# Turning the residual rows by four sets of 32 rows instead of two sets of 64

### What does this kernel compute?

```python
# first block, per layer
x = layer_norm(ALPHA * x + mix, ln_mix_g[layer], ln_mix_b[layer])
x = layer_norm(ALPHA * x + swiglu(x, ffn_w_in[layer], ffn_w_out[layer]),
               ln_ffn_g[layer], ln_ffn_b[layer])
# second block, per layer
m = hybrid_mixer(rmsnorm(h, mix_pre_norm[l]), w_in[l], ...)
h = h + rmsnorm(m, mix_post_norm[l])
f = swiglu_2(rmsnorm(h, ffn_pre_norm[l]), w_gate[l], w_up[l], w_down[l])
h = h + rmsnorm(f, ffn_post_norm[l])
```

### What does the change do?

`turn_x` turns four sets of 32 rows, each into a bank of its own (tb banks 0 to 3), in place of two sets of 64 rows into two banks for each half. Tile t and half h choose the columns in those banks. ScalarE waits until both halves of a tile are turned; it copies each half in two pieces (sets 0 and 1 from banks 0 and 1, sets 2 and 3 from banks 2 and 3), and for the second half it waits before each piece for VectorE's subtraction of the first half's piece on the same banks. VectorE subtracts by the same pieces. The semaphore counts follow. The first turn of the kernel (`turn_half`) stays as it was.

```diff
--- before.py
+++ after.py
@@ -378,7 +378,8 @@
         silu_done, glu_done = sem("silu_done"), sem("glu_done")
         h_turned, h_high, h_low = stage("h_turned", NC), stage("h_high", NC), stage("h_low", NC)
         bounds = list(range(NB))
-        x_turned, x_high, x_low = (stage(n, 4, bounds) for n in ("x_turned", "x_high", "x_low"))
+        x_turned = stage("x_turned", 4, bounds)
+        x_high, x_low = stage("x_high", 8, bounds), stage("x_low", 8, bounds)
         acc_read = stage("acc_read", NT, bounds)
         spread = stage("spread", NT, [k for k in bounds if is_ln[k]])
         half_squared, half_gained, squared = (
@@ -512,6 +513,15 @@
         def by_group(bank):
 
             return tb[:, bank:bank + 2, 0:4 * GROUP].rearrange("p r (b j) -> p b r j", b=4)
+
+        def by_rows(t, h, p):
+
+            col = SEQ * t + P * h
+            return tb[:, 2 * p:2 * p + 2, col:col + P].rearrange("p r (b j) -> p b r j", b=4)
+
+        def row_pair(tile, t, h, p):
+
+            return tile[:, 4 * h:4 * h + 4, P * t + GROUP * p:P * t + GROUP * (p + 1)]
 
         def as_groups(ap):
 
@@ -738,11 +748,11 @@
                 hi, lo, wh, wl = a_hi[:, 0, 0:P], a_lo[:, 0, 0:P], w_hi[:, 0, 0:CH], w_lo[:, 0, 0:CH]
                 bank = ps[:, IN_BANK[0][0], :]
                 pe.wait_ge(first_high, 1)
-                pe.wait_ge(x_high.sem, 1)
+                pe.wait_ge(x_high.sem, 2)
                 nc.tensor.matmul(bank, hi, wh, start=True, stop=False)
                 pe.wait_ge(left_low, 1)
                 nc.tensor.matmul(bank, hi, wl, start=False, stop=False)
-                pe.wait_ge(x_low.sem, 1)
+                pe.wait_ge(x_low.sem, 2)
                 nc.tensor.matmul(bank, lo, wh, start=False, stop=False)
 
             def first_rows(hook):
@@ -752,7 +762,7 @@
                 spin(2)
                 turn_half(1, 0)
                 first_passes()
-                pe.wait_ge(x_low.sem, 2)
+                pe.wait_ge(x_low.sem, 4)
                 half_unit(0, 0, 1)
                 half_unit(0, 1, 0)
                 half_unit(0, 1, 1).then_inc(w_used, 1)
@@ -762,9 +772,9 @@
                 half_unit(1, 1, 0)
                 turn_half(1, 1)
                 half_unit(1, 1, 1).then_inc(w_used, 1)
-                pe.wait_ge(x_low.sem, 3)
+                pe.wait_ge(x_low.sem, 6)
                 half_unit(2, 0, 0)
-                pe.wait_ge(x_low.sem, 4)
+                pe.wait_ge(x_low.sem, 8)
                 half_unit(2, 0, 1)
                 half_unit(2, 1, 0)
                 half_unit(2, 1, 1).then_inc(w_used, 1)
@@ -783,7 +793,7 @@
                         for q in range(4):
                             if c == 0 and q % 2 == 0:
 
-                                pe.wait_ge(x_low.sem, x_low.at(kk, 2 * t + q // 2))
+                                pe.wait_ge(x_low.sem, x_low.at(kk, 4 * t + 2 * (q // 2) + 1))
                             if t == 0 and c == 1 and q == (2 if kk == 1 else 3):
                                 turn_x(kk, 1)
                             v = Unit(u0 + 4 * c + q)
@@ -854,9 +864,9 @@
                 for h in range(2):
                     pe.wait_ge(x_ready.sem, x_ready.at(kk - 1, 2 * t + h))
                     for b in range(4):
-                        for r in range(2):
-                            group = slice(GROUP * r, GROUP * (r + 1))
-                            tr = nc.tensor.transpose(tb[:, 2 * h + r, GROUP * b:GROUP * (b + 1)],
+                        for r in range(4):
+                            group, col = slice(32 * r, 32 * (r + 1)), SEQ * t + P * h + 32 * b
+                            tr = nc.tensor.transpose(tb[:, r, col:col + 32],
                                                      src[group, CH * h + P * b:CH * h + P * (b + 1)], ident[group, group])
                     tr.then_inc(x_turned.sem, 1)
 
@@ -1280,7 +1290,7 @@
 
                 act.wait_ge(x_turned.sem, 2 * h + t + 1)
                 nc.scalar.activation(a_hi[:, 4 * h:4 * h + 4, P * t:P * (t + 1)],
-                                     tb[:, 2 * h + t, :].rearrange("p (b n) -> p b n", b=4), ACT.Copy).then_inc(x_high.sem, 1)
+                                     tb[:, 2 * h + t, :].rearrange("p (b n) -> p b n", b=4), ACT.Copy).then_inc(x_high.sem, 2)
 
             def high(v):
 
@@ -1296,10 +1306,12 @@
                 fed[0] = max(fed[0], min(n, U_END))
 
             def x_split(kk, t):
+                act.wait_ge(x_turned.sem, x_turned.at(kk, 2 * t + 1))
                 for h in range(2):
-                    act.wait_ge(x_turned.sem, x_turned.at(kk, 2 * t + h))
-                    nc.scalar.activation(as_groups(a_hi[:, 4 * h:4 * h + 4, P * t:P * (t + 1)]), by_group(2 * h),
-                                         ACT.Copy).then_inc(x_high.sem, 1)
+                    for p in range(2):
+                        if h:
+                            act.wait_ge(x_low.sem, x_low.at(kk, 4 * t + p))
+                        nc.scalar.activation(as_groups(row_pair(a_hi, t, h, p)), by_rows(t, h, p), ACT.Copy).then_inc(x_high.sem, 1)
 
             def load_rows(k):
                 if k >= NB:
@@ -1718,17 +1730,17 @@
 
             def first_split(t, h):
 
-                dve.wait_ge(x_high.sem, 2 * h + t + 1)
+                dve.wait_ge(x_high.sem, 2 * (2 * h + t + 1))
                 part = slice(4 * h, 4 * h + 4), slice(P * t, P * (t + 1))
                 V.tensor_tensor(a_lo[:, part[0], part[1]], tb[:, 2 * h + t, :].rearrange("p (b n) -> p b n", b=4),
-                                a_hi[:, part[0], part[1]].bitcast(F32), ALU.subtract).then_inc(x_low.sem, 1)
+                                a_hi[:, part[0], part[1]].bitcast(F32), ALU.subtract).then_inc(x_low.sem, 2)
 
             def x_split(kk, t):
                 for h in range(2):
-                    dve.wait_ge(x_high.sem, x_high.at(kk, 2 * t + h))
-                    part = slice(4 * h, 4 * h + 4), slice(P * t, P * (t + 1))
-                    V.tensor_tensor(as_groups(a_lo[:, part[0], part[1]]), by_group(2 * h),
-                                    as_groups(a_hi[:, part[0], part[1]].bitcast(F32)), ALU.subtract).then_inc(x_low.sem, 1)
+                    for p in range(2):
+                        dve.wait_ge(x_high.sem, x_high.at(kk, 4 * t + 2 * h + p))
+                        V.tensor_tensor(as_groups(row_pair(a_lo, t, h, p)), by_rows(t, h, p),
+                                        as_groups(row_pair(a_hi, t, h, p).bitcast(F32)), ALU.subtract).then_inc(x_low.sem, 1)
 
             def boundary(k, t, first=0, second=0):
```

### Where does the old version spend its time?

One profiled execution on the slowest core, in us unless ns is written; L12 is line 12 of the kernel. 1 busy time (PEld: TensorE's weight loads), 2 busy tenths in 40 slices (PEclk: granted clock), 3 DMA queues, 4 the chain that ended last, 5 costly groups with the idle time before them and its releaser, 6 DMA issues.

```text
span 1153.0 us, 18804 instructions
## 1 busy us (share of the span) xinstructions
PE 1141.1 (99%) x7018; PEld 933.5 (81%) x7018; DVE 784.5 (68%) x1162; ACT 604.1 (52%) x897; POOL 44.7 (4%) x71
## 2 busy tenths in 40 slices
PE   9999999999999999999999999999999999999998
PEld 7987888888868888888777788888887778888886
DVE  6788655558897865654779777566466977765641
ACT  5455544525964554442566665445357576544530
POOL 0120000000000000000000100000000010000000
PEclk9999999999999999999999999999999999999999
DMA  9756876645724687664576168767548524977650
GB/s 341 227 188 219 268 219 216 210 154 184 246 92 146 214 262 220 214 213 152 173 242 193 40 199 287 223 214 226 164 147 274 165 94 147 286 215 219 214 169 37
DMA packets 189066, 228.03 MB, mean 198 GB/s; under 512 B 16497, under 2 KB 132889, under 8 KB 188992
## 3 DMA queue, kind: packets, MB, share of 16 engines
q1 hardware_dynamic: 183600, 215.10, 59.0%
q10 hardware_dynamic: 5040, 11.64, 3.1%
q0 software_dynamic: 352, 0.30, 0.2%
HBM read 212.29 MB, written 1.06 MB: 185 GB/s over the span
## 4 chain that ended last, share of the span: by engine, by line
PE 47%; DVE 2%; ACT 1%; issue 0%; ACTq 0%; POOL 0%; POOLq 0%; DVEq 0%
PE ps L665 15%; PE ps L667 14%; PE ps L666 14%; DVE w_lo L1700 1%; PE ps L1055 1%; PE ps L1112 1%; ACT w_hi L1291 0%; PE ps L1137 0%; PE ps L859 0%; PE ps L1085 0%; PE ps L1104 0%; PE ps L1101 0%; ACTq L1312 0%; DVE nbuf L2024 0%; PE ps L1084 0%
## 5 line engine op out<-in xcount | busy, mean ns | idle before, releaser
L1700 DVE TENSOR_TENSOR w_lo<-raw,w_hi 128x1024 fp32r<-128x1024 f32 x377 | 447.6, 1220 | 120.4 <-ACT w_hi L1291 117.1
L1291 ACT ACTIVATE w_hi<-raw 128x1024 fp32r<-128x1024 f32 x377 | 383.0, 1056 | 155.8 <-DMA raw<-ffn_w_in 35.2
L665 PE MATMUL ps<-w_hi,a_hi 128*128 128x512 f32 x991 | 390.2, 394 | 1.3 <-DVE a_lo L1723 0.7
L667 PE MATMUL ps<-w_hi,a_lo 128*128 128x512 f32 x991 | 386.0, 389 | 0.0
L666 PE MATMUL ps<-w_lo,a_hi 128*128 128x512 f32 x991 | 385.7, 389 | 0.0
L665 PEld LDWEIGHTS ps<-w_hi,a_hi 128*128 128x128 f32 x991 | 185.9, 188 | 42.7 <-DVE a_lo L1723 1.8
L667 PEld LDWEIGHTS ps<-w_hi,a_lo 128*128 128x128 f32 x991 | 186.0, 188 | 39.2
L666 PEld LDWEIGHTS ps<-w_lo,a_hi 128*128 128x128 f32 x991 | 186.1, 188 | 37.4
L665 PE MATMUL ps<-w_hi,h_hi 128*128 128x512 f32 x480 | 188.4, 393 | 0.5 <-DVE h_lo L2202 0.4
L666 PE MATMUL ps<-w_lo,h_hi 128*128 128x512 f32 x480 | 186.8, 389 | 0.0
L667 PE MATMUL ps<-w_hi,h_lo 128*128 128x512 f32 x480 | 186.8, 389 | 0.0
(11 more groups left out here) (229 smaller groups left out, 795.2 us busy)
## 6 DMA issues: line engine op xcount, KB each, us to landing
raw<-ffn_w_in SPq DMA_DIRECT2D x176, 256.0 KB, 4.1
raw<-w_in SPq DMA_DIRECT2D x96, 256.0 KB, 3.7
raw<-ffn_w_out SPq DMA_DIRECT2D x88, 256.0 KB, 3.2
raw<-w_gate SPq DMA_DIRECT2D x88, 256.0 KB, 3.4
raw<-w_up SPq DMA_DIRECT2D x88, 256.0 KB, 4.0
raw<-w_down SPq DMA_DIRECT2D x88, 256.0 KB, 3.3
moved<-turned SPq DMA_DIRECT2D x176, 64.0 KB, 2.6
raw<-od_w_in SPq DMA_DIRECT2D x40, 256.0 KB, 3.5
```

The lines of the kernel that those rows point to most:

```text
L665: nc.tensor.matmul(ps[:, bank, :], hi, wh, start=first, stop=False)
L667: return nc.tensor.matmul(ps[:, bank, :], lo, wh, start=False, stop=last)
L1291: nc.scalar.activation(w_hi[:, v.slot, :], raw[:, v.slot, :], ACT.Copy).then_inc(w_high, 1)
L1700: V.tensor_tensor(w_lo[:, v.slot, :], raw[:, v.slot, :], w_hi[:, v.slot, :].bitcast(F32), ALU.subtract).then_inc(w_low, 1)
```

### How long did it take before?

| | |
|---|---|
| median of the runs | 1154.82 us |
| the profiled execution's own time | 1154.83 us |
| its span in the profile | 1153.0 us |
| TensorE matmul busy | 1141.1 us (99%) |
| VectorE busy | 784.5 us (68%) |
| ScalarE busy | 604.1 us (52%) |
| granted TensorE clock, mean | 0.998 |

### Did it help?

The edit hardly moved the run time (+0.18%).

The changed kernel takes 1156.43 us (median of 22 runs, 1156.04 to 1158.15) against 1154.48 us before (median of 22): 1.95 us more, a ratio of 1.0018 with a 95% interval of 1.0012 to 1.0024. One of the 22 executions of the kernel before took 4018.13 us, and the ratio is of the others. The profiled execution took 1156.33 us, with a span of 1154.1 us; the span is the time from the first to the last instruction.

The account below looks back on a forecast made before the run. The prediction took TensorE, busy 99% of the span, as the bound. Shorter turns, about -1.4 us, and waits for the later split, about +2 us, summed to +0.6 us: 1155.5 us, range 1151 to 1163 us.

Parts of the forecast that it names:

- Both terms of the sum: Over 14 turns: shorter turns on TensorE, about -1.4 us, and waits for `a_lo`, about +2 us; together +0.6 us.
- extra costs of the smaller copies lie off the path: ScalarE's copies: extra fixed costs of smaller pieces add no time, since TensorE waits almost nowhere for weights.
- A shorter turn, about -1.4 us: Residual-row turns on TensorE: 0.45 to 0.7 us each, likely 0.55, against 0.64 before; about -0.1 us times 14.
- the number of instructions is no bar: Turns: 32 transposes need not take longer than 16, since 32 small matmuls had started within 0.46 us.
- the four sets of rows overlap wholly: Turns, best case: with whole overlap of four row sets, a turn takes 0.35 us and the kernel 1152 us.
- A wait for `a_lo`, the low part of the turned rows, at nearly every turn, about +2 us: After nearly every turn, TensorE's next weight load waits 0.1 to 0.2 us because ScalarE starts after both halves.
- The estimate of 1.5 us: After a turn: first copy 0.38 us and two subtractions of 0.42 us end about 1.5 us later; 1.26 to 1.37 covered.
- The strongest case for a slower kernel: Turn time goes by weight loads, 1.28 us for 32: 9 us more, 1166 us with waits; slower by over 2%: 0.02.

### Why was the prediction right on the whole, and wrong in its parts?

The forecast was 1155.5 us (1151 to 1163), +0.6 us over before; 1156.43 us was measured, 1.95 us more than before. Direction and range held. Both terms of the sum were off, and the main cause was not among them: counted from the start of tile 0's turn, ScalarE goes back to copying weights 0.75 us later, and TensorE waits 1.57 us in all for low weights (the low parts of the weights, which VectorE subtracts from ScalarE's copies).

- **The main cause, which the prediction ruled out.** It said that extra costs of the smaller copies lie off the path, "since TensorE waits almost nowhere for weights". This is the step that failed; the same path was also left out for the later start and for ScalarE's waits for VectorE. The list of waits shows who waits, not how much room is left. ScalarE left tile 0's split (its copies and VectorE's subtractions after the turn) 0.75 us later, so its next weight copy, VectorE's next weight subtraction and the whole of tile 1's boundary came 0.73 us later at the first boundary, and TensorE waited for low weights for 0.77, 0.50 and 0.30 us at three of the seven boundaries, 1.57 us. With tile 0's turn and split put back alone the kernel took 1154.89 us and those waits were gone; with tile 1's put back alone it took 1156.70 us and they stayed.
- **A shorter turn, about -1.4 us.** The turn was put at a likely 0.55 us; it took 0.62 instead of 0.64 us, so 14 turns give -0.3 us, of which about -0.2 us is left when the two traces are matched matmul by matmul. That the number of instructions is no bar was right. Nor did the four sets of rows overlap wholly, which was to give 0.35 us a turn and 1152 us in all.
- **A wait for `a_lo`, the low part of the turned rows, at nearly every turn, about +2 us.** In the changed kernel's trace there is none: the first half's two subtractions are done 1.36 us after the turn, not 1.5 us, and the matmul they serve starts on time. The estimate of 1.5 us added up single durations, and back to back they overlap: four subtractions of 0.42 us took 1.63 us, four copies of 0.38 us 1.21 us. But the mechanism is real. When only the later start was put into the kernel before, with whole halves, `a_lo` came 1.51 us after the turn, TensorE slipped after 12 of 14 turns and the kernel took 1156.27 us. By the two traces, the change's pieces just make up for its own later start where TensorE needs `a_lo`.
- **The strongest case for a slower kernel**, a turn whose time goes by its 32 weight loads (1.28 us a turn, 1166 us in all), did not come: 32 loads took 0.62 us.
- **What the sum is made of.** Waits for low weights +1.57 us and the turns -0.2 us; about 0.2 us at the start, where the table load is late; and 0.3 us outside the span (2.18 against 1.85 us, medians of all executions), which the prediction could not see. That makes 1.9 us, against 1.95 us measured. The 0.2 us at the start is read from traces only. With tile 0's turn and split put back, the median span was 1152.7 us, as before, against the changed kernel's 1154.2 us. The spans of the two profiled executions differ by 1.1 us only: the one of the kernel before lost 0.88 us at 585 us, when issuing a transfer held ScalarE for 1.57 us. When only the counts were doubled, that issue took 0.54 us and the wait was gone; with the later start alone a wait of 0.7 us stood there too. How often it occurs is not known.

So the total came out within a microsecond of the forecast in part by luck: a wait that did not occur was counted, and one that did was not.

### What carries over to other kernels?

When a helper engine does a job between its turns at feeding a shared stream, the job's length matters even where the list of waits shows nothing: ask how late the next item on that engine may start, and follow it to the next engine. Here the next item came 0.73 us late; starting the copies later gives 0.25 us of it, cutting them into pieces at most 0.12 us, and the rest is left for the waits for the partner and the three together. Where the path had no slack, at the first boundary, TensorE paid it one for one. Look also for small losses that recur: in the kernel with the later start alone, twelve turns with some 0.14 us each made 1.7 us that no list of waits showed.

### What did the runs show of the hardware that was not expected?

- 32 transposes of 32 rows by 128 columns go by in 0.62 us, 16 of 64 rows in 0.64 us: 19 and 40 ns each, where each load is shown with 0.14 us. So the loads overlap, and in these two kernels neither the number of weight loads nor of matmuls sets the time. The Trainium skill, in "TensorE: Matmul & The Clock Gate", section "The mechanism", says that a weight load overlaps matmuls in flight only when the row group differs; both kernels alternate row groups, and the times agree with loads that overlap across them. Going from two groups to four brought 0.02 us.
- When ScalarE's first copy raised a semaphore by two instead of one, the activation table load of 1.28 us in front of it came to wait for the first turn, as the copy does: the load started at 5.17 us instead of 1.18 us. Doubling the count in the kernel before moved it in the same way (5.18 us), and putting the first counts back to one in the changed kernel moved it back (1.19 us). TensorE lost 0.2 us by it in the trace, not 1.28 us.
- An execution's time less its span had a median of 1.84 to 1.87 us in the kernels that copy whole halves (the kernel before, and it with doubled counts or with the later start alone) and of 2.18 to 2.25 us in all those that copy some halves in pieces, with 64-row turns too. What the 0.3 to 0.4 us is made of stays open.
